# First attention of a two-block kernel: TensorE issues the next head's scores ahead of this head's transposes

## The chip, the cores and the metric

One NeuronCore of one Trainium2 chip runs the whole program. The metric is the device time of one execution in microseconds. Five engines matter: TensorE (PE, with its weight loads as PEld), VectorE (DVE), ScalarE (ACT), the DMA engines, and SyncE (SP), which issues the transfers.

## What is computed

Two transformer blocks on 512 tokens of width 1024, all in float32. The first has a feed-forward part, a mixer with 16 attention heads of width 64, and a second feed-forward part. The second block adds 16 meta tokens and has a gated linear attention, a latent attention and a mixture of 64 experts. The change lies in the mixer of the first block, whose 16 heads are of two kinds:

```python
def stick_breaking_attention(q, k, v):            # heads 0 to 7
    z = q @ k^T * scale
    log_beta = log_sigmoid(z)
    log_keep = where(mask, log_sigmoid(-z), 0.0)  # mask: key before query
    later = lax.cumsum(log_keep, axis=3, reverse=True) - log_keep
    w = where(mask, exp(log_beta + later), 0.0)
    out = w @ v

def forgetting_attention(q, k, v, log_f_cum):     # heads 8 to 15, q and k rms-normed
    z = q @ k^T * scale + log_f_cum[queries] - log_f_cum[keys]
    p = softmax(where(mask, z, -inf))             # mask: key up to query
    out = p @ v
```

## The kernel before

The heads are worked one after another, in a loop written out by hand for each engine; semaphores tie the engines together, and every engine takes its instructions in the order in which they are written. Queries and keys are in four blocks of 128, and only the ten blocks on and under the diagonal are computed (1280 columns in all).

On TensorE one pass of the loop over h (line 1025) has four steps:

- `turn(h)` (line 941) waits until the weights of head h are ready (`s_p`), transposes the ten 128x128 blocks of them into the PSUM banks 3, 4 and 5 and signals `s_pt`.
- `scores(h + 1)` (line 925) multiplies the queries and keys of the next head into the PSUM banks 0, 1 and 2 and signals `s_z`. It waits for the pair's queries and keys: `s_qc` and `s_kc` for the heads 0 to 7, the normed ones (`s_qn`, line 2084, and `s_fm`) from head 8.
- `head_out(h)` (line 950) multiplies the values with the transposed weights. It waits for `s_ptc`, which counts the two copies of the transposes out of PSUM: bank 3 by DVE (`turned_out`, line 2061), banks 4 and 5 by ACT (line 1593).
- a projection of a later pair of heads: `second_half` (line 989) after an even head, `first_half` (line 969) after an odd one. At heads 13 and 14 part of the output projection (`mix`, line 1001) stands in their place, and after head 15 comes the rest of it (line 1053).

On ACT one pass (line 1590) is: copy of the transposes, then for the next head either `softplus_log` (lines 1563 to 1568) and later `stick_weights` (line 1572), or `forget_exp` (line 1578), with copies of projections between them.

On DVE one pass (line 2103) is: copy of the transposes, then for the heads up to 7 `head_copy(h)` (lines 2073 and 2074) and `log_weights(h + 1)` (lines 2033 to 2041, signals `s_zz`); from then on `masked_max(h + 1)` (lines 2048 and 2051), `head_copy(h)` and `forget_probs(h + 1)`. After even heads from 6 on `normed(p + 1, ...)` (line 2082) makes the queries and keys of the next pair of forgetting heads. `head_copy` signals `s_o`, for which the projections into bank 6 wait.

The PSUM banks 0 to 2 hold the scores of one head at a time: those of head h + 1 may be written once those of head h have been read for the last time, by line 2041 in the heads 0 to 7 (`s_zz`) and by line 1578 in the others (`s_e`).

Of the kernel before, what the change touches and what calls it, by code (L numbers as in the profile page):

```python
# [128 lines left out]
def build(nc, a, out):  # L129
    ctx = ExitStack()  # L130
    with ctx:
# [3 lines left out]
        def sem(name):  # L135
            return ctx.enter_context(nc.semaphore(name))
# [49 lines left out]
        N_HEAD = 16  # L186
# [60 lines left out]
        s_zz = sem("log_weights_ready")  # L247
        s_mx = sem("max_ready")
        s_e = sem("exp_ready")
# [202 lines left out]
        def unit_psum(n):  # L452
            b = 2 * (n % 2)
            _, _, m, wide, _ = UNITS[n]
            return ps[0:m, b:b + 2, 0:TOK // 2] if wide else ps[0:m, b, :]
# [295 lines left out]
        def _(pe):  # L751
# [173 lines left out]
            def scores(h):  # L925
                p, hh = h // 2, h % 2
                if p < 4:
                    pe.wait_ge(s_qc, p + 1)
                    pe.wait_ge(s_kc, p + 1)
                    q, k = qb[p % 2][hh * HD:(hh + 1) * HD, :], kb[p % 2][hh * HD:(hh + 1) * HD, :]  # L930
                else:
                    pe.wait_ge(s_qn, 2 * (p - 4) + 2)
                    pe.wait_ge(s_fm, h - 7)
                    q, k = qF[p % 2][hh], kF[p % 2][hh]
                for t in range(4):
                    n = P * (t + 1)
                    b, at = Z_AT[t]
                    last = mm(ps[:, b, at:at + n], q[:, t * P:(t + 1) * P], k[:, 0:n], start=True, stop=True)  # L938
                last.then_inc(s_z, 1)

            def turn(h):
                pe.wait_ge(s_p, h + 1)
                for (q, k), b in BLOCK_AT.items():
                    at = TILE_AT[q] + k * P
                    dst = ps[:, 3, b * P:(b + 1) * P] if b < 4 else \
                        ps[:, 4 + (b - 4) // 3, (b - 4) % 3 * P:(b - 4) % 3 * P + P]
                    last = nc.tensor.transpose(dst, buf2[:, at:at + P], ident)  # L947
                last.then_inc(s_pt, 1)

            def head_out(h):  # L950
                p, lo = h // 2, h % 2 * HD
                pe.wait_ge(s_vc, p + 1)
                pe.wait_ge(s_ptc, 2 * h + 2)
                if h < 14:
                    if h % 2:
                        pe.wait_ge(s_vc, p + 2)
                    elif p + 1 < 4:
                        pe.wait_ge(s_qc, p + 2)
                    else:
                        pe.wait_ge(s_kc, p + 2)  # L960
                else:
                    pe.wait_ge(s_wp, 2 if h == 14 else 5)
                for two in HEAD_TURNS:
                    for half, (q, k) in enumerate(two):
                        last = mm(ps[half * HD:(half + 1) * HD, 6, q * P:(q + 1) * P], vt[p % 2][:, k, lo:lo + HD],
                                  PT[:, BLOCK_AT[q, k], :], start=(k == 0), stop=(k == q))
                last.then_inc(s_pv, 1)

            def first_half(n, heads):
                pe.wait_ge(filled[PAIR_SLOT[n]], pair_have[n])  # L970
                if n < 4:
                    pe.wait_ge(s_qc if n == 1 else s_kc, 1 if n == 1 else n)
                    project(n, 1, 7, 0, 4)
                    if heads:
                        pe.wait_ge(s_o, heads + 1)
                    project(n, 0, 6).then_inc(s_q, 1)
                else:
                    if n == 4:
                        pe.wait_ge(s_kc, 4)
                    else:  # L980
                        pe.wait_ge(s_qln, 2 * (n - 4))
                    project(n, 0, 7).then_inc(s_q, 1)
                    pe.wait_ge(s_o, heads + 1)
                    project(n, 1, 6).then_inc(s_k, 1)
                    pe.wait_ge(s_qsq, 2 * (n - 4) + 1)
                    pe.wait_ge(s_qc, n + 1)
                    mm(ps[:, 7, :], const("head_ones"), eb[:, 0, :], start=True, stop=True).then_inc(s_qss, 1)

            def second_half(n, heads):
                if n < 4:  # L990
                    project(n, 1, 7, 4, KC).then_inc(s_k, 1)
                else:
                    pe.wait_ge(s_qsq, 2 * (n - 4) + 2)
                    pe.wait_ge(s_qln, 2 * (n - 4) + 1)
                    mm(ps[:, 7, :], const("head_ones"), eb[:, 1, :], start=True, stop=True).then_inc(s_qss, 1)
                pe.wait_ge(s_o, heads + 1)
                values(n, 6)
# [3 lines left out]
            def mix(d, bank, f0, f1):  # L1001
                for f in range(f0, f1):
                    if f == 7:
                        pe.wait_ge(s_o, N_HEAD + 1)
                    last = mm(ps[:, bank, :], wo[f // 4][:, f % 4, d * P:(d + 1) * P], oT[:, f, :], start=(f == f0), stop=(f == f1 - 1))  # L1005
                return last
# [17 lines left out]
            pe.wait_ge(s_f1, 1)  # L1024
            for h in range(N_HEAD):
                p = h // 2
                turn(h)
                if h + 1 < N_HEAD:
                    scores(h + 1)
                else:  # L1030
                    pe.drain().then_inc(freed[0], 1)
                head_out(h)
                if h % 2 and p + 2 < N_PAIR:
                    first_half(p + 2, h + 1)
                elif not h % 2 and p + 1 < N_PAIR:
                    second_half(p + 1, h + 1)
                elif h < 15:
                    if h == 13:
                        for n, s in enumerate((4, 5)):
                            pe.wait_ge(filled[s], u.take(s, 1)[0] + 16)  # L1040
                    for d in range(3 * (h - 13), 3 * (h - 13) + 3):
                        bank = 7 - (d % 3) % 2
                        if bank == 6:
                            pe.wait_ge(s_o, h + 2)
                        elif d:
                            pe.wait_ge(s_wp, d if d == 3 else d - 1)
                        else:
                            pe.wait_ge(s_qln, 8)
                        mix(d, bank, 0, 4).then_inc(s_wo, 1)
# [187 lines left out]
            for un in range(GH * NT):  # L1237
                h, t = un // NT, un % NT
# [1234 lines left out]
```

## Time and profile before

| what | value |
|---|---|
| median of 3 runs | 2472.19 us (2471.54 to 2479.42) |
| the profiled execution | 2473.32 us, its span 2471.3 us |
| PE, DVE, ACT busy over the span | 88%, 39%, 20% |
| loop over the 16 heads on TensorE | about 507 to 755 us |

The profile is one execution. Its span runs from the first to the last instruction. A group of instructions is named by engine and line, with `out<-in` by the program's names, the shapes and the type; in the timeline the first two columns are start and length in us, and the note in brackets is the idle time of the engine just before, with what ended it.

### The profile page before, as it was taken

What the parts mean: (1) busy time and instruction counts of PE and PEld (TensorE: products, weight loads), DVE (VectorE), ACT (ScalarE), POOL (GpSimd) and SP (SyncE); (2) the same over time, 40 slices, a digit from 0 to 9 for tenths busy, and PEclk for the clock granted to TensorE, in tenths of its full rate; (3) what the DMA queues carried; (4) which work ended last, traced back from release to release, by engine and by line L of the source; (5) the groups of instructions that cost most, each with busy time, mean ns of one, the idle gap of its engine ahead of it and who ended that gap; (6) DMA issues with size and microseconds to landing.
All of it is one profiled execution on the core that took longest, in us unless ns stands there. A gap on an engine that the chain in (4) does not pass through costs nothing.

```text
span 2471.3 us, 34403 instructions
## 1 busy us (share of the span) xinstructions
PE 2185.4 (88%) x14459; PEld 1530.6 (62%) x14459; DVE 971.9 (39%) x1715; ACT 499.1 (20%) x1029; POOL 0.2 (0%) x4
## 2 busy tenths in 40 slices
PE   8999999999999999999999997777777777777776
PEld 5888888766564888888654655444444444444443
DVE  3777653154443444453313525323222222222223
ACT  3111100244323111100221311111111111111112
POOL 0000000000000000000000000000000000000000
PEclk8999999999999999999999998988988898998988
DMA  7565721411202224221401033999999999999997
GB/s 276 170 227 182 247 94 47 102 30 48 94 1 68 69 85 133 68 94 47 146 14 69 1 158 125 421 428 428 428 429 428 428 429 429 429 429 429 429 429 300
DMA packets 149364, 549.04 MB, mean 222 GB/s; under 512 B 8320, under 2 KB 101776, under 8 KB 123552
## 3 DMA queue, kind: packets, MB, share of 16 engines
q1 hardware_dynamic: 149280, 547.82, 56.3%
q8 instruction: 65, 1.06, 0.2%
q14 instruction: 19, 0.16, 0.0%
HBM read 545.70 MB, written 2.10 MB: 222 GB/s over the span
## 4 chain that ended last, share of the span: by engine, by line
PE 62%; DMA 31%; DVE 4%; ACT 1%; issue 1%; SPq 1%; ACTq 0%; PEldq 0%; DVEq 0%; PEld 0%
DMA slots<-in_expert_w_up 29%; PE ps L824 18%; PE ps L867 11%; PE ps L1358 7%; PE ps L914 4%; PE ps L1005 2%; PE ps L1084 2%; PE ps L1279 2%; PE ps L920 2%; DMA slots<-in_w_mod 2%; PE ps L938 1%; PE ps L1079 1%; PE ps L1082 1%; PE ps L1224 1%; PE ps L947 1%
## 5 line engine op out<-in xcount | busy, mean ns | idle before, releaser
L1358 PE MATMUL ps<-slots,xT 128*32 128x256 f32 x4052 | 296.4, 455 | 195.8 <-DMA slots<-in_expert_w_up 175.7
L1358 PEld LDWEIGHTS ps<-slots,xT 128*32 128x32 f32 x4052 | 155.0, 130 | 324.3 <-DMA slots<-in_expert_w_up 183.9
L824 PE MATMUL ps<-hT,slots 128*128 128x256 f32 x1408 | 314.1, 382 | 3.7 <-ACT hT L1478 3.4
L824 PEld LDWEIGHTS ps<-hT,slots 128*128 128x128 f32 x1408 | 268.4, 191 | 42.8 <-issue 3.8
L824 PE MATMUL ps<-slots 128*128 128x256 f32 x1056 | 238.0, 382 | 5.5 <-DVE slots L1882 5.5
L824 PEld LDWEIGHTS ps<-slots 128*128 128x128 f32 x1056 | 201.1, 191 | 33.5 <-issue 6.3
L2392 DVE COPY hT<-ps 128x128 f32<-128x128 f32 x64 | 18.5, 289 | 419.1 <-PE ps L1365 419.1
L2398 DVE TENSOR_TENSOR big<-ps,big 128x512 f32<-128x512 f32 x128 | 88.3, 691 | 222.9 <-PE ps L1391 222.9
L1376 PE MATMUL ps<-slots,hT 128*32 128x256 f32 x2048 | 123.8, 381 | 30.6 <-DVE hT L2392 30.6
L1752 ACT ACTIVATE xT<-ps 32x256 f32<-32x256 f32 x256 | 95.9, 374 | 261.6 <-PE ps L1376 259.4
L1746 ACT ACTIVATE big<-ps 32x256 f32<-32x256 f32 x128 | 47.8, 373 | 400.9 <-PE ps L1358 400.2
L1391 PE MATMUL ps<-xT,hT 128*128 128x512 f32 x256 | 123.5, 618 | 3.5 <-DVE big L2398 1.9
L867 PE MATMUL ps<-big,slots 128*128 128x256 f32 x528 | 116.6, 379 | 0.0
L1324 PEld LDWEIGHTS ps<-xT,big 128*128 128x128 f32 x960 | 108.3, 192 | 6.2 <-issue 6.2
L1324 PE MATMUL ps<-xT,big 128*128 128x128 f32 x960 | 111.2, 277 | 0.0
L867 PEld LDWEIGHTS ps<-big,slots 128*128 128x128 f32 x528 | 100.3, 190 | 13.6
L1376 PEld LDWEIGHTS ps<-slots,hT 128*32 128x32 f32 x2048 | 72.1, 109 | 58.5 <-issue 34.1
L914 PE MATMUL ps<-hT,slots 128*128 128x512 f32 x240 | 105.8, 596 | 0.0
L1943 DVE SCALAR_TENSOR_TENSOR xT<-ps,small,xT 128x256 f32<-128x256 f32 x56 | 27.1, 483 | 169.1 <-PE ps L867 169.1
L1391 PEld LDWEIGHTS ps<-xT,hT 128*128 128x128 f32 x256 | 39.5, 188 | 81.0 <-DVE big L2398 64.8
L1463 ACT ACTIVATE tmp<-xT 128x512 f32<-128x512 f32 (+1 forms) x32 | 20.1, 633 | 290.7 <-DVE xT L1943 254.6
L914 PEld LDWEIGHTS ps<-hT,slots 128*128 128x128 f32 x240 | 44.8, 190 | 54.6 <-issue 54.5
(364 smaller groups left out, 2596.3 us busy)
## 6 DMA issues: line engine op xcount, KB each, us to landing
slots<-in_expert_w_down SPq DMA_DIRECT2D x64, 2048.0 KB, 25.0
slots<-in_expert_w_gate SPq DMA_DIRECT2D x63, 2048.0 KB, 18.5
slots<-in_expert_w_up SPq DMA_DIRECT2D x63, 2048.0 KB, 23.0
slots<-in_w_mod SPq DMA_DIRECT2D x18, 2048.0 KB, 12.0
slots<-in_w_gate SPq DMA_DIRECT2D x22, 1024.0 KB, 5.5
slots<-in_w_up SPq DMA_DIRECT2D x22, 1024.0 KB, 8.1
slots<-in_w_down SPq DMA_DIRECT2D x8, 2816.0 KB, 10.5
slots<-in_w_in SPq DMA_DIRECT2D x24, 512.0 KB, 5.8
```

The source lines that it names most:

```text
L824: last = mm(bank[:, g], lhs[:, g, k], rhs[:, k], start=(first and g == 0 and k == 0), stop=(k == 3), skip_group_check=True)
L867: last = mm(bank, lhs[:, f], rhs[:, f], start=(first and f == 0), stop=(f == N_ITEM - 1), skip_group_check=True)
L914: last = mm(ps[:, bank, :], pair_w[p][:, k, m, :], hT[:, k, META:TOK], start=(k == 0), stop=(k == KC - 1))
L920: last = mm(ps[:, bank, t * P:(t + 1) * P], hT[:, k, META + t * P:META + (t + 1) * P], pair_w[p][:, k, 2, :], start=(k == 0), stop=(k == K ...
L1005: last = mm(ps[:, bank, :], wo[f // 4][:, f % 4, d * P:(d + 1) * P], oT[:, f, :], start=(f == f0), stop=(f == f1 - 1))
L1084: last = mm(ps[0:m, b, :], w2(it)[:, k, c0:c0 + m], hT[:, k, META:TOK], **flags)
L1324: last = mm(flat[:, 2048 + k * P:2048 + (k + 1) * P], u2[:, t, k * P:(k + 1) * P], hot[:, t, :], start=(t == 0), stop=(t == NT - 1))
L1358: last = mm(ps[at:at + CAP, j, 0:256], xsT[:, k, i * CAP:(i + 1) * CAP], w[g][k][:, 256 * h:256 * (h + 1)], start=(k == 0), stop=(k == KC ...
L1376: last = mm(ps[g * CAP:(g + 1) * CAP, 2 + j, 0:256], hid[j][:, c, :], w[:, c, g * 256:(g + 1) * 256], start=(c == 0), stop=(c == 3))
L1391: mm(ps[:, 4 + n % 2, :], gate_rows[:, n // 2, :], ys[:, n % 2 * 512:(n % 2 + 1) * 512], start=True, stop=True).then_inc(s_cmb, 1)
L1752: last = av(ys[i * CAP:(i + 1) * CAP, g * 256:(g + 1) * 256], ps[g * CAP:(g + 1) * CAP, 2 + i % 2, 0:256], ACT.Copy)
L2398: v.tensor_tensor(h2[:, t, g * 512:(g + 1) * 512], ps[:, 4 + g, :], h2[:, t, g * 512:(g + 1) * 512], ALU.add).then_inc(s_sum, 1)
```

## The change

Inside the loop, the next head's scores are issued ahead of this head's transposes instead of behind them. They get a wait of their own, for the last reading of this head's scores. The drain that frees the memory of queries and keys after the last head stays behind the last transposes.

```diff
             for h in range(N_HEAD):
                 p = h // 2
+                if h + 1 < N_HEAD:
+                    pe.wait_ge(*((s_zz, h + 1) if h < 8 else (s_e, 4 * (h - 7))))
+                    scores(h + 1)
                 turn(h)
-                if h + 1 < N_HEAD:
-                    scores(h + 1)
-                else:
+                if h + 1 == N_HEAD:
                     pe.drain().then_inc(freed[0], 1)
                 head_out(h)
```

## Rows read from the trace of the kernel before

**Rows 1.** The page: busy time, the DMA line of the 40 slices, the chain.
```profile
PE 2185.4 (88%) x14459; PEld 1530.6 (62%) x14459; DVE 971.9 (39%) x1715; ACT 499.1 (20%) x1029; POOL 0.2 (0%) x4
...
DMA  7565721411202224221401033999999999999997
...
PE 62%; DMA 31%; DVE 4%; ACT 1%; issue 1%; SPq 1%; ACTq 0%; PEldq 0%; DVEq 0%; PEld 0%
```
**Rows 2.** Waits, 480 to 806 us: waiter, releaser, us in total, times, longest.
```profile
PEld ps L947 <- ACT big L1572: 2.8, 3, 1.9
PE ps L920 <- DVE big L2074: 3.5, 3, 1.2
```
**Rows 3.** Timeline, head 1 (start us, length us, engine, line, shapes).
```profile
522.90 1.31 PE L947 MATMUL ps<-cst,big 128*128 128x128 f32 x10
...
524.14 2.42 PE L938 MATMUL ps<-slots 64*128 64x128 f32 x8
524.25 0.81 ACT L1593 ACTIVATE big<-ps 128x768 f32<-128x768 f32 x1 [0.82 <-PE ps L947]
...
526.49 1.31 PE L965 MATMUL ps<-big 128*64 128x128 f32 x20
```
**Rows 4.** Timeline, head 15, the only one without scores behind its transposes.
```profile
751.18 1.25 PE L947 MATMUL ps<-cst,big 128*128 128x128 f32 x10
...
752.47 0.81 ACT L1593 ACTIVATE big<-ps 128x768 f32<-128x768 f32 x1 [9.03 <-PE ps L947]
...
753.38 1.31 PE L965 MATMUL ps<-big 128*64 128x128 f32 x20 [0.95 <-ACT big L1593]
```
**Rows 5.** Timeline of PE alone, heads 6 and 7.
```profile
607.91 1.31 PE L965 MATMUL ps<-big 128*64 128x128 f32 x20
...
610.18 7.41 PE L920 MATMUL ps<-slots,hT 128*128 128x128 f32 x64
619.32 1.31 PE L947 MATMUL ps<-cst,big 128*128 128x128 f32 x10 [1.73 <-ACT big L1572]
620.97 2.42 PE L938 MATMUL ps<-slots 72*128 72x128 f32 x8 [0.34 <-DVE slots L2082]
623.32 1.31 PE L965 MATMUL ps<-big 128*64 128x128 f32 x20
```
**Rows 6.** Timelines of ACT and of DVE, head 7's softplus to head 8's operands.
```profile
608.01 0.81 ACT L1565 ACTIVATE big<-ps 128x768 f32<-128x768 f32 x1 [1.28 <-PE ps L938]
...
619.40 1.51 DVE L2082 SCALAR_TENSOR_TENSOR slots<-tmp,cols,eb 64x512 f32<-64x512 f32 x2
```
**Rows 7.** Timelines of PE and of DVE, head 8.
```profile
639.26 1.25 PE L947 MATMUL ps<-cst,big 128*128 128x128 f32 x10
640.35 2.32 PE L938 MATMUL ps<-slots 72*128 72x128 f32 x8
642.61 1.31 PE L965 MATMUL ps<-big 128*64 128x128 f32 x20
...
646.14 7.41 PE L920 MATMUL ps<-slots,hT 128*128 128x128 f32 x64 [1.17 <-DVE big L2074]
...
640.55 0.69 DVE L2067 COPY big<-ps 128x512 f32<-128x512 f32 x1 [9.95 <-PE ps L947]
642.72 0.89 DVE L2048 TENSOR_TENSOR ps<-ps,cst 128x128 f32<-128x128 f32 x4 [1.47 <-PE ps L938]
```
**Rows 8.** Waits of the DMA queue of SP, 480 to 1560 us.
```profile
SPq L697 <- DVE hT L2263: 99.7, 1, 99.7
```
**Rows 9.** Timeline of PE, the first matmuls of the second feed-forward part that waited.
```profile
806.23 2.05 PE L824 MATMUL ps<-slots 128*128 128x256 f32 x4 [5.13 <-DVE slots L1882]
```
**Rows 10.** Windows: stretch, length, PE, PEld, DVE, ACT, POOL busy, PEclk, DMA share, GB/s.
```profile
808.00:810.00 2.00, 2.00 (x6) 1.57 (x5) 2.00 (x3) 0.00 (x0) 0.00 (x0) 0.50 0.00 0
...
812.00:814.00 2.00, 2.00 (x11) 1.75 (x10) 0.56 (x2) 0.43 (x1) 0.00 (x0) 1.00 0.00 0
708.00:722.00 14.00, 12.72 (x102) 10.46 (x102) 8.37 (x20) 5.05 (x13) 0.00 (x0) 1.00 0.01 1
```

## The prediction

> **What bounds the kernel now.** I read the page first, for which resource sets the end. TensorE is busy 88% of the span, the chain that ended last is 62% TensorE and 31% DMA, and the DMA line of the slices is full only in the last third [rows 1]. So the kernel has two regimes: TensorE paces everything up to about 1545 us, and the transfers of the expert weights pace the rest. The attention that is changed lies in the first regime. Its heads take from 507 to 755 us. What starts the second regime is not free of it: the queue of SP waits 99.7 us for work of the second attention before it may ask for the first expert [rows 8], so a delay in the first attention reaches the end one for one.
>
> Next I read the waits inside the attention, to see how much TensorE idles there, since that is all that a new order could fill. It is little. Before its transposes (L947) TensorE waits three times for the exponential of the weights (L1572), 2.8 us in all, of which one is 1.9 us [rows 2]; that one is head 7, where the matmuls idle 1.73 us, with 0.34 us more before the scores of head 8 [rows 5]. Before the values projection (L920) it waits three times for the copy of a head's output (L2074), 3.5 us in all, at the heads 8, 10 and 12 [rows 2]. Everywhere else one group of matmuls starts as the one before it ends.
>
> Last I read the timeline of single heads, to see what hides what. In head 1 the transposes start at 522.90 and the scores at 524.14; ACT copies the transposes out of PSUM from 524.25 for 0.81 us, while the scores run to 526.49, and then the output matmuls (L965) start with no gap [rows 3]. The scores are the cover of the copy. Head 15 has no scores behind its transposes, and shows the copy without cover: transposes at 751.18, copy at 752.47, output matmuls at 753.38, with 0.95 us idle before them [rows 4].
>
> **The change, part by part.** No instruction is added or removed but 15 waits. The order within a head turns from transposes, scores, output into scores, transposes, output. Fourteen heads now idle as head 15 does, and head 7 does so too.
>
> *An ordinary head of the first kind (0 to 6).* From the start of the transposes to the start of the output it took 3.59 us in head 1 [rows 3]. Now it takes the scores, 526.49 - 524.14 = 2.35 us, and then what head 15 takes, 753.38 - 751.18 = 2.20 us [rows 4], together 4.55 us. That is 1.0 us more, seven times: +7.0 us. The bounds of the exposed copy are 0.81 us (the copy alone, without any hand-over) and 1.17 us (the longest idle that a hand-over to TensorE ended among the later heads, [rows 7]); I take the 0.95 us, as it is the same instructions in the same engines.
>
> *What these heads give back.* Two of the three waits for L1572 are short, 2.8 - 1.9 = 0.9 us together [rows 2], part of which is the ordinary distance between two weight loads. The exponential now has the 2.35 us of the scores as cover, so they go. I take 0.4 us, between 0 and 0.9. What is late next is the copy already counted. The added wait is not late: it asks only for L2041, which ends before the exponential begins.
>
> *Head 7.* Here the moved scores meet another wait. Scores of head 8 need the normed queries and keys (L2082), which DVE makes after the log weights of head 7 [rows 6]. Behind the waiting scores TensorE now has queued the transposes of head 7, whose weights have long been ready; ACT, DVE and the output of head 7 wait for those. Reckoned from the output matmuls of head 6 (607.91) [rows 5]: the softplus used to start 0.10 us behind them (608.01) and L2082 ends at 619.40 + 1.51 = 620.91, which is 12.90 us later [rows 6]. Now the softplus follows the ACT copy and so starts about 0.15 us ahead of the output (copy 0.91 us ahead of it [rows 4], for 0.81 us, the next instruction some 0.05 us early). So L2082 ends 12.75 us after the output of head 6 starts, the scores begin 0.06 us later (620.97 against 620.91), take 2.35 us (623.32 - 620.97), and transposes and copy 2.20 us: 17.36 us. It was 623.32 - 607.91 = 15.41 us [rows 5]. So +1.95 us, the old 1.73 and 0.34 us of waiting already set against it. TensorE idles about 3.1 us in one piece here: the values projection ends at 617.59 + 1.0 and the scores start at 620.91 - 0.15 + 1.0 on the same clock.
>
> *Heads 8, 10 and 12.* Two parts of the exposed copy fall where TensorE waited anyway. What matters is the DVE chain: copy of the transposes, masking and maximum, copy of the output, then L920. The transposes start 2.26 us later (642.61 - 640.35), the DVE copy 1.29 us behind them (640.55 - 639.26) at 642.81, and the masking right behind its 0.69 us at about 643.45, where it used to start at 642.72 [rows 7]. From there nothing changes, so L920 starts about 0.75 us later. The output matmuls and the small product behind them end before that. Three times: +2.25 us, between 3 x 0.69 and 3 x 1.1.
>
> *Heads 9, 11, 13 and 14.* From transposes to output took 642.61 - 639.26 = 3.35 us [rows 7] and now takes 2.26 + 2.20 = 4.46 us: 1.1 us, four times, +4.4 us. The copy of the output is needed only behind a projection of seven us (3.5 us at heads 13 and 14), which covers its delay. Head 15 is as it was.
>
> *Queues.* SP gets no instruction and no wait more, POOL has none in this part. The loads for the pairs and for the next feed-forward part are released by TensorE's drains, which move with it; TensorE never waits for them here [rows 2].
>
> **The sum.** 7.0 - 0.4 + 1.95 + 2.25 + 4.4 = +15.2 us. The profiled execution is 2473.32 us (span 2471.3 us and 2.0 us around it) and would be 2488.5 us. It stands 1.1 us over the median of the runs, 2472.19 us, so the median would be 2487.4 us, 0.6% up.
>
> **Rivals.**
>
> *The clock falls at head 7.* The 3.1 us of idling is longer than any in the attention now; gaps of 1.2 us leave the granted clock at 1.00, as from 708 to 722 [rows 10]. After 5.13 us of idling, up to 806.23 [rows 9], the clock was 0.50, the lower level of 1.2 GHz, still from 808 to 810, with TensorE working: 6 matmuls in those 2 us, and 11 in the 2 us from 812 at 1.00 [rows 10]. Half of the time from 806.23 to 810 was lost, 1.9 us. It would give 2487.4 + 1.9 = 2489.3 us. For it: a gap between one that keeps the clock and one that loses it. Against it: it is nearer in time to the first. Chance 12%. The Trainium skill, "TensorE: Matmul & The Clock Gate", section Part 1: The HAM clock gate, has the array's clock halved after idling and given back after steady work; rows 9 and 10 agree in both directions.
>
> *The early scores pay (not slower).* The scores head the longest chain of a head: softplus, log weights, exponential, transposes. If this chain paced the heads, starting it ahead of the transposes would shorten every head, and the copies would fall into time in which TensorE waits anyway. The waits to be filled are 0.4 + 1.73 + 0.34 + 3.5 = 6.0 us [rows 2, 5], which would give 2466.2 us. It decides where the exposed copy costs under 6.0 / 14 = 0.4 us a head. Head 15 speaks against it with 0.95 us, and so does that TensorE waits in front of only three of 16 transposes. Chance 4%.
>
> *The delay is taken up later.* If the expert stream started by its own pace, the end would move by less: half of the sum gives 2479.8 us. Rows 8 speak against it. Chance 6%.
>
> **How the numbers follow.** The forecast has 78%. About 0.3% (7.4 us) is what a measurement of this kernel can tell from no change. Slower by more: forecast and clock, 90%. Within it: most of the other two, 9%. Faster by more: 1%, as even all the waits together are only 6.0 us. For the range: the exposed copies at 0.7 us (no longer than DVE's 0.69 us copy) take 14 x 0.25 = 3.5 us and a little for the shift behind it, so 2482.5 us at the low end; 0.2 us more for each, 2.8 us, with the clock's 1.9 us, gives 2492.1, say 2492.0 us.
>
> **What would show it.** Idle of about 0.95 us before L965 in nearly all heads, released by the ACT copy, 15 us in all against 0.9 us; the waits for L1572 gone; one wait of about 3.1 us before the scores of head 8, released by L2082; the waits before L920 shrunk from 1.17 to about 0.8 us; the loop over the heads about 15 us longer and every later stage as long as before. The prediction is wrong if the copy costs clearly less than 0.9 us where it lies open, if the scores of another head wait too, or if the later stages change.

## The result and the profile after

The changed kernel takes 2492.99 us (median of 5 runs, 2491.85 to 2493.57); the kernel before, run beside it, takes 2473.28 us. The ratio is 1.0070, with a 95% interval of 1.0054 to 1.0087: slower, by 19.7 us between the medians, where 15.2 us were forecast. The profiled execution takes 2492.31 us with a span of 2490.3 us, 19.0 us more than before.

The page of the changed kernel, busy time and chain. Work is the same, so the added time is waiting:

```profile
PE 2191.4 (88%) x14459; PEld 1534.0 (62%) x14459; DVE 971.7 (39%) x1715; ACT 499.0 (20%) x1029; POOL 0.2 (0%) x4
...
PE 61%; DMA 31%; DVE 4%; issue 2%; ACT 1%; SPq 1%; ACTq 0%; PEldq 0%; DVEq 0%; PEld 0%
```

TensorE's waits in the changed kernel, 480 to 826 us (waiter, releaser, us in total, times, longest us). Lines from 1025 on have moved down by one:

```profile
PE ps L965 <- issue: 14.2, 15, 0.9
...
PE ps L938 <- DVE slots L2083: 3.1, 1, 3.1
PE ps L920 <- DVE big L2075: 2.2, 3, 0.8
...
PE ps L938 <- issue: 1.8, 7, 0.3
PE ps L965 <- ACT big L1594: 0.9, 1, 0.9
```

Against [rows 2]: the wait for L1572 is gone, the one before L920 has shrunk from 3.5 to 2.2 us, and 15 waits before the output matmuls have come, 0.95 us each. The trace puts them down to "issue" and not to the ACT copy. But they are as long as the one in head 15, which it does put down to the copy; in head 1 the copy below ends at 526.07 + 0.81 = 526.88 us and the output matmuls start 0.10 us behind it, as they do in head 15; and an experiment below takes the waits away by covering the copy. The wait of 3.1 us before the scores of head 8 is there too.

The timeline in head 1, with the copy by ACT (answers to [rows 3]), and of TensorE in head 15 (to [rows 4]):

```profile
522.39 2.39 PE L938 MATMUL ps<-slots 64*128 64x128 f32 x8 [0.26 <-issue]
524.72 1.31 PE L947 MATMUL ps<-cst,big 128*128 128x128 f32 x10
526.07 0.81 ACT L1594 ACTIVATE big<-ps 128x768 f32<-128x768 f32 x1 [3.30 <-PE ps L947]
...
526.98 1.31 PE L965 MATMUL ps<-big 128*64 128x128 f32 x20 [0.95 <-issue]
...
772.30 1.31 PE L965 MATMUL ps<-big 128*64 128x128 f32 x20 [0.95 <-ACT big L1594]
```

The same timeline from head 6 to head 8 (answers to [rows 5] and [rows 7]):

```profile
614.18 1.31 PE L965 MATMUL ps<-big 128*64 128x128 f32 x20 [0.95 <-issue]
...
616.44 7.41 PE L920 MATMUL ps<-slots,hT 128*128 128x128 f32 x64
626.98 4.25 PE L938 MATMUL ps<-slots 72*128 72x128 f32 x8 [3.12 <-DVE slots L2083]
631.02 2.34 PE L947 MATMUL ps<-cst,big 128*128 128x128 f32 x10
634.31 2.40 PE L965 MATMUL ps<-big 128*64 128x128 f32 x20 [0.95 <-issue]
...
651.80 2.32 PE L938 MATMUL ps<-slots 72*128 72x128 f32 x8
653.96 1.26 PE L947 MATMUL ps<-cst,big 128*128 128x128 f32 x10
656.16 1.31 PE L965 MATMUL ps<-big 128*64 128x128 f32 x20 [0.95 <-issue]
...
659.28 7.41 PE L920 MATMUL ps<-slots,hT 128*128 128x128 f32 x64 [0.75 <-DVE big L2075]
```

Behind the 3.12 us of idling the groups are longer: scores 4.25 us, transposes 2.34 us, output 2.40 us, where the same groups take 2.32, 1.26 and 1.31 us one head later. The windows of that stretch show why (PEclk is the third column from the right):

```profile
626.00:627.00 1.00, 0.02 (x1) 0.06 (x1) 0.86 (x2) 0.00 (x0) 0.00 (x0) 1.00 1.14 345
627.00:628.00 1.00, 1.00 (x4) 0.86 (x5) 0.00 (x0) 0.00 (x0) 0.00 (x0) 0.68 1.18 316
628.00:630.00 2.00, 2.00 (x4) 1.01 (x3) 0.00 (x0) 0.00 (x0) 0.00 (x0) 0.50 1.20 291
...
637.00:638.00 1.00, 1.00 (x2) 0.33 (x2) 0.77 (x3) 0.80 (x4) 0.00 (x0) 0.70 1.02 410
```

The granted clock is at its lower level, 0.50 or 1.2 GHz, from about 627.4 to 637.6 us, just behind the idling.

From here on "length" is the time from the start of the scores of head 0 to the start of the output matmuls of head 15. It was 753.38 - 487.48 = 265.90 us and is 772.30 - 485.65 = 286.65 us: +20.75 us. The span grew by 19.0 us because the work ahead of these scores happened to be 1.83 us shorter in this execution; from the output of head 15 to the end it is 1718.0 us, against 1717.9 us before. So all of the cost arises in the loop and arrives at the end unchanged.

### The profile page after: what moved, and what is told of

Same layout as the page of the kernel before. It is cut to its first block, busy times and chain, and to the rows that moved or that the text cites. A ratio compares the mean times of both kernels' runs of the same rounds, so it can differ in the third digit from the quotient of the medians.

```text
span 2490.3 us, 34403 instructions
## 1 busy us (share of the span) xinstructions
PE 2191.4 (88%) x14459; PEld 1534.0 (62%) x14459; DVE 971.7 (39%) x1715; ACT 499.0 (20%) x1029; POOL 0.2 (0%) x4
## 4 chain that ended last, share of the span: by engine, by line
PE 61%; DMA 31%; DVE 4%; issue 2%; ACT 1%; SPq 1%; ACTq 0%; PEldq 0%; DVEq 0%; PEld 0%
DMA slots<-in_expert_w_up 28%; PE ps L824 17%; PE ps L867 11%; PE ps L1359 7%; PE ps L914 4%; DMA slots<-in_w_mod 2%; PE ps L1005 2%; PE ps L1085 2%; PE ps L1280 2%; PE ps L920 2%; PE ps L938 2%; PE ps L1080 1%; PE ps L1083 1%; PE ps L1225 1%; DVE acc L1836 1%
## 5 line engine op out<-in xcount | busy, mean ns | idle before, releaser
L824 PE MATMUL ps<-hT,slots 128*128 128x256 f32 x1408 | 314.4, 382 | 4.1 <-ACT hT L1479 3.4
L824 PEld LDWEIGHTS ps<-hT,slots 128*128 128x128 f32 x1408 | 268.6, 191 | 43.4 <-issue 3.8
L824 PE MATMUL ps<-slots 128*128 128x256 f32 x1056 | 237.8, 382 | 5.3 <-DVE slots L1883 5.3
L824 PEld LDWEIGHTS ps<-slots 128*128 128x128 f32 x1056 | 200.9, 191 | 33.2 <-issue 6.0
L867 PE MATMUL ps<-slots 128*128 128x256 f32 x352 | 78.6, 379 | 0.0
```

The source lines that it names most:

```text
L824: last = mm(bank[:, g], lhs[:, g, k], rhs[:, k], start=(first and g == 0 and k == 0), stop=(k == 3), skip_group_check=True)
L867: last = mm(bank, lhs[:, f], rhs[:, f], start=(first and f == 0), stop=(f == N_ITEM - 1), skip_group_check=True)
```

## The experiments

My theory after the result: each reordered head pays its open copy, head 7 pays for the normed operands, and the low clock behind head 7 adds some 4 us. The rivals: the clock falls for another cause, or the price is that of the order and not of the copy.

**Everything but head 7** (against the changed kernel).

```diff
-                if h + 1 < N_HEAD:
+                early = h + 1 < N_HEAD and h != 7
+                if early:
                     pe.wait_ge(*((s_zz, h + 1) if h < 8 else (s_e, 4 * (h - 7))))
                     scores(h + 1)
                 turn(h)
+                if h + 1 < N_HEAD and not early:
+                    scores(h + 1)
```

> Length is counted from the start of the scores of head 0 to the start of the output of head 15: 265.90 us before, 286.65 us with the change (+20.75 us). Theory (each reordered head pays its open copy, and head 7 pays for the wait on L2082 and for the lower clock behind it): with head 7 alone in the old order the heads 0 to 6 cost 8.1 us, the heads 8 to 14 6.4 us, head 7 gives 0.25 us back, so +14.2 us, and the granted clock stays at 1.00 through the attention. Rival (the clock falls because TensorE idles a little in every head, wherever head 7 stands): a low stretch is still there and the length is +18 us or more.

Measured: length 280.07 us, +14.17 us, clock 1.00 in the whole attention, ratio 1.0054 (1.0036 to 1.0073). As forecast by the theory. The 14 gaps of 0.95 us did not lower the clock here, and head 7 alone is worth 6.6 us.

**Head 7 alone** (the same edit with `early = h == 7`).

> Only head 7 has the new order. Theory: TensorE idles 3.1 us ahead of the scores of head 8, which adds 2.0 us, and the clock falls to 0.50 behind it as in the changed kernel, which adds 4.3 us: +6.3 us. Rival (the single wait is not enough, the clock falls only behind seven heads with gaps of 0.95 us): the clock stays at 1.00 and the length is +2.0 us.

Measured: length 274.15 us, +8.25 us, ratio 1.0017 (1.0002 to 1.0033). TensorE's timeline at head 7:

```profile
620.55 4.44 PE L938 MATMUL ps<-slots 72*128 72x128 f32 x8 [3.43 <-DVE slots L2086]
...
628.07 2.40 PE L965 MATMUL ps<-big 128*64 128x128 f32 x20 [0.95 <-issue]
```

The fall comes without any other reordered head, so the rival is out. The idling is 3.43 us, not 3.12, as head 6 in its old order starts the softplus 0.31 us later against its output (0.11 us behind the start of it, not 0.20 us ahead). By the working of the prediction the wait costs 1.95 + 0.3 = 2.25 us, so the clock costs an estimated 6.0 us here, where 4.3 us were forecast: it was low for over 13 us, from 621 to 634 us, well into the projection. The ratio over ten executions is worth only some 4 us (0.5 to 8 us), so this one profile need not be the usual case.

**Products in the wait of head 7** (against the changed kernel). Three products with a result that is overwritten are put into the idle time.

```diff
                     pe.wait_ge(*((s_zz, h + 1) if h < 8 else (s_e, 4 * (h - 7))))
+                    if h == 7:
+                        for k in range(3):
+                            mm(ps[:, 4, :], ident, hT[:, k, META:TOK], start=True, stop=True)
                     scores(h + 1)
```

> The changed kernel with three products of 128x512 into the idle bank 4 ahead of the scores of head 8 (their result is overwritten by the transposes), so that TensorE works some 2.6 of the 3.1 us. Theory (the idling lowers the clock): clock 1.00, scores of head 8 back at about 2.3 us from 4.25 us, length 20.75 - 4.3 = +16.4 us. Rival (the matmuls of head 7 are slow for another reason, such as the transfers that start at 624 us): they stay slow and the length stays at +20.7 us.

```profile
624.35 2.84 PE L1031 MATMUL ps<-hT,cst 128*128 128x512 f32 x6
627.31 2.42 PE L938 MATMUL ps<-slots 72*128 72x128 f32 x8
629.57 1.26 PE L947 MATMUL ps<-cst,big 128*128 128x128 f32 x10
631.77 1.31 PE L965 MATMUL ps<-big 128*64 128x128 f32 x20 [0.95 <-issue]
```

A window of the same stretch (granted clock 1.00, DMA share 1.20):

```profile
628.00:630.00 2.00, 2.00 (x10) 1.18 (x9) 0.00 (x0) 0.00 (x0) 0.00 (x0) 1.00 1.20 290
```

Measured: length 282.19 us, +16.29 us, clock 1.00, ratio 1.0059 (1.0042 to 1.0077). The groups of head 7 are back at their full speed although the transfers run beside them all the same. So it was the low clock that made them slow, and it cost 286.65 - 282.19 = 4.46 us in the profiled execution of the changed kernel. That the products kept the clock up rests on this one profile; the ratio does not tell this kernel from the changed one.

**The open copy in the old order.** One wait is added to the kernel before.

```diff
                 turn(h)
                 if h + 1 < N_HEAD:
+                    pe.wait_ge(s_ptc, 2 * h + 2)
                     scores(h + 1)
```

> The kernel before, old order, with one wait for the copies of the transposes put between transposes and scores. Theory (the price of the new order is the copy that lies open, 0.95 us and 0.06 us of transition): 15 heads pay 1.0 us, +15.2 us, clock 1.00. Rival (the price is in the order itself, in where the scores stand against the softplus chain, and the copy would be hidden by the chain): well under 8 us.

Measured: length 290.43 us, +24.5 us, ratio 1.0080 (1.0055 to 1.0104). The ordinary heads did as forecast: from output to output the heads 0 to 1 and 1 to 2 take 16.75 and 16.15 us against 15.78 and 15.19 us, so 0.97 and 0.96 us more. But the sum missed by 9 us. Most of it is the clock, an estimated 7.7 us by comparing each head that has a fall with its like that has none. It is low behind head 7 (about 628 to 638 us), and for about 3.4 us each in the heads 3, 10 and 14, where nothing but the gap at the transposes comes right before it: 0.90 us in the heads 3 and 14, 1.16 us in head 10. The rest is that the even heads from 6 to 12 wait 1.16 us and not 0.90 us: ACT is busy with the norms of the next pair (L1562) when their transposes end, and the copy starts later. Head 3, timeline and windows:

```profile
555.22 1.31 PE L947 MATMUL ps<-cst,big 128*128 128x128 f32 x10
557.42 2.62 PE L938 MATMUL ps<-slots 64*128 64x128 f32 x8 [0.90 <-ACT big L1594]
559.98 2.40 PE L965 MATMUL ps<-big 128*64 128x128 f32 x20
```

```profile
558.00:559.00 1.00, 1.00 (x5) 0.70 (x4) 0.00 (x0) 0.00 (x0) 0.00 (x0) 1.00 1.17 332
559.00:560.00 1.00, 1.00 (x4) 0.04 (x3) 0.00 (x0) 0.00 (x0) 0.00 (x0) 0.76 1.19 289
560.00:562.00 2.00, 2.00 (x21) 1.98 (x20) 0.00 (x0) 1.88 (x3) 0.00 (x0) 0.50 1.10 271
```

So the clock can fall with a gap of 0.90 us as the longest of the head, while eight other heads with the same gap kept it in this execution.

**The heads 0 to 6 alone** (`early = h < 7`).

> The new order in the heads 0 to 6 alone, the old one from head 7 on. Theory (each head pays its open copy): these seven heads add 8.1 us, head 7 gives back 0.3 us since its softplus starts that much earlier against the output of head 6, the rest is as before: +7.8 us from the start of the scores of head 0 to the start of the output of head 15, clock 1.00.

Measured: length 273.67 us, +7.77 us, ratio 1.0031 (1.0018 to 1.0045). As forecast; with the 6.4 us of the heads 8 to 14 it gives the 14.17 us of the run without head 7.

**The copy covered by the projection** (against the heads 0 to 6 alone). The part of the next projection that goes into bank 7 moves between transposes and output; `part` 0 is that part, `part` 1 the rest. The call sites:

```diff
                 turn(h)
...
+                if early:
+                    first_half(p + 2, h + 1, 0) if h % 2 else second_half(p + 1, h + 1, 0)
                 head_out(h)
+                rest = 1 if early else None
                 if h % 2 and p + 2 < N_PAIR:
-                    first_half(p + 2, h + 1)
+                    first_half(p + 2, h + 1, rest)
                 elif not h % 2 and p + 1 < N_PAIR:
-                    second_half(p + 1, h + 1)
+                    second_half(p + 1, h + 1, rest)
```

> As heads_0_6, but the part of the projection that goes into bank 7 (3.5 us in the heads 0 to 4, 6.9 us in head 5, one product of 1.0 us in head 6) is issued between the transposes and the output of each of these heads, so the copy lies beside matmuls again while scores stay ahead of transposes. Theory (the open copy is the price, not the order): the 0.95 us gaps before L965 are gone in these heads, and 0.1 to 0.2 us of transition a head is left: +0.5 to +1.5 us. Rival (scores ahead of transposes cost something by themselves, for instance by starting the softplus chain later against TensorE's work): +5 us or more.

Measured: length 273.80 us, +7.90 us, ratio 1.0023 (1.0009 to 1.0037). The number is the one of the rival (+5 us or more), not of the theory. But the timeline of head 0 shows another reason than the order:

```profile
507.41 2.42 PE L938 MATMUL ps<-slots 64*128 64x128 f32 x8
509.76 1.31 PE L947 MATMUL ps<-cst,big 128*128 128x128 f32 x10
510.91 3.60 PE L914 MATMUL ps<-hT,slots 128*128 128x512 f32 x8
514.43 1.31 PE L965 MATMUL ps<-big 128*64 128x128 f32 x20
516.71 7.41 PE L920 MATMUL ps<-slots,hT 128*128 128x128 f32 x64 [0.96 <-DVE big L2092]
```

The gap before L965 is gone, and one as long stands behind it: the projection had been the cover of the copy of the output (L2073 and L2074 in the kernel before), and cannot cover both as one piece.

**The cover split in two.** In the heads 0 to 5 (`early = h < 6`) half of that part goes ahead of the output and half behind it. One of three such lines, against the run before:

```diff
-                    project(n, 1, 7, 0, 4)
+                    project(n, 1, 7, 2 if part == 1 else 0, 2 if part == 0 else 4)
```

> New order in the heads 0 to 5, with one half of the projection into bank 7 (1.7 us; 3.5 us in head 5) between the transposes and the output of a head and the other half behind the output. In heads_0_6_cover the whole of it went in between: the copy of the transposes was hidden, and TensorE idled 0.96 us right behind the output instead, waiting for the copy of the output (L2073, L2074), which that projection had hidden before. Theory (two copies of about 0.95 us each want a cover of their own, and the order itself costs only the transition of 0.1 to 0.2 us a head): both gaps are gone, +0.7 to +1.3 us over the six heads. Rival (the scores ahead of the transposes cost some 1.1 us a head wherever the copies lie): +6 us or more.

```profile
522.88 2.39 PE L938 MATMUL ps<-slots 64*128 64x128 f32 x8 [0.31 <-issue]
525.21 1.31 PE L947 MATMUL ps<-cst,big 128*128 128x128 f32 x10
526.35 1.88 PE L914 MATMUL ps<-hT,slots 128*128 128x512 f32 x4
528.17 1.31 PE L965 MATMUL ps<-big 128*64 128x128 f32 x20
529.41 8.85 PE L914 MATMUL ps<-hT,slots 128*128 128x512 f32 x20
```

Measured: no gap but the 0.31 us ahead of the scores is left in head 1. From the start of the scores of head 0 to the output of head 6, which has the old order, it is 121.32 us against 120.43 us before: +0.9 us for six heads, as forecast, where the same heads cost 6.9 us with the copy open. The ratio is 1.0000 (0.9986 to 1.0013). So the order itself costs 0.15 us a head and the open copy the rest.

The length is 270.08 us and not 266.8 us, for a reason that the edit has no part in. At head 7, in the old order and with the wait of [rows 5], the clock fell this time (0.50 from 622 to 628 us, about 3.3 us lost):

```profile
619.83 1.31 PE L947 MATMUL ps<-cst,big 128*128 128x128 f32 x10 [1.72 <-ACT big L1591]
621.49 4.64 PE L938 MATMUL ps<-slots 72*128 72x128 f32 x8 [0.34 <-DVE slots L2101]
```

**One product in the wait** (`range(1)` in place of `range(3)`), and the same kernel a second time.

> As fill_7 with one product in place of three, so that TensorE idles about 2.2 us ahead of the scores of head 8. Theory (the clock was lost by the 3.1 us of idling, and 2.2 us is near the 2.0 us that leave it at 1.00 before the second feed-forward part): clock 1.00 and +16.3 us, as with three products. Rival (a gap of 2.2 us with the gap of 0.95 us behind it is enough to lose the clock): a low stretch behind head 7, +19 us or more.

> The kernel with one product in the wait, once more. It fell behind 1.8 us of idling at head 7, while the kernel before keeps the clock at 1.7 us there. If that depends on the work, the fall is there again and the length is 285.4 us; if it depends on the moment, it may be absent and the length 282.2 us.

Scores of head 8 in the first and in the second execution:

```profile
628.82 4.64 PE L938 MATMUL ps<-slots 72*128 72x128 f32 x8 [1.83 <-DVE slots L2086]
```

```profile
625.38 2.90 PE L938 MATMUL ps<-slots 72*128 72x128 f32 x8 [1.83 <-DVE slots L2086]
```

Measured: lengths 285.43 us (ratio 1.0062, 1.0038 to 1.0087) and 283.69 us (one execution). The idling was 1.83 us, not 2.2 us, and the theory that it would keep the clock is wrong. The fall cost 3.2 us in one execution and 1.5 us in the other, with the same work and the same idling.

**Both kernels once more.**

> The changed kernel once more. If the fall of the clock behind head 7 belongs to its work (3.1 us of idling among short groups), it is there again and the length is 286 to 287 us. If it is a matter of chance, as the runs of one kernel that differ by some 10 us together with their mean clock (2471.3 us at 0.956, 2484.6 us at 0.951) suggest, the length is 282.3 us in an execution without it, or more than 287 us with falls at other heads.

> The kernel before once more, for its own falls of the clock. If they depend on the moment, a second profile shows a different set of low stretches, in the attention at head 7 (265.9 us without, 269 us or more with one) or in another stage; if they depend on the work alone, the length is 265.9 us again.

Measured: the changed kernel has a length of 285.36 us, with the idling of 3.11 us and the fall behind it again, now worth 285.36 - 282.19 = 3.2 us (the length is 0.6 us under the forecast); ratio 1.0066 (1.0049 to 1.0083). Its two profiles show the fall at head 7 and nowhere else in the loop. The kernel before has 265.89 us and no fall in the loop, as in its first profile. But outside the loop its falls are at other places. TensorE waits 1.98 us for L1478 twice, ahead of L1012 and of L824. In the first profile the clock fell behind the first of the two (0.50 from 466 to 468 us) and was 1.00 behind the second:

```profile
464.32 8.89 PE L1012 MATMUL ps<-hT,slots 128*128 128x256 f32 x32 [1.98 <-ACT hT L1478]
...
793.84 7.26 PE L824 MATMUL ps<-hT,slots 128*128 128x256 f32 x32 [1.98 <-ACT hT L1478]
```

```profile
466.00:468.00 2.00, 2.00 (x6) 1.55 (x6) 2.00 (x8) 2.00 (x5) 0.00 (x0) 0.50 0.48 117
...
794.00:796.00 2.00, 2.00 (x10) 1.41 (x10) 2.00 (x7) 2.00 (x5) 0.00 (x0) 1.00 0.00 0
```

In the second profile of the same kernel it is the other way round (1.00 from 466 to 468 us, 0.50 from 794 to 796 us):

```profile
464.12 7.98 PE L1012 MATMUL ps<-hT,slots 128*128 128x256 f32 x32 [1.98 <-ACT hT L1478]
...
792.72 8.83 PE L824 MATMUL ps<-hT,slots 128*128 128x256 f32 x32 [1.98 <-ACT hT L1478]
```

The expectation for one product had taken 2.0 us of idling to leave the clock at 1.00, from the second of these places alone. At 1.98 us of idling the same work keeps or loses the clock from one execution to the next. The wait ahead of L1012 is in all 14 profiles of this case, and the clock fell behind it in nine of them.

**A version that beats both.** The trace of before shows a gap that neither order closes: L920 waits for the copy of the output, which stands behind the masking on DVE [rows 7]. At the even heads from 8 on the two are swapped in the kernel before.

```diff
                 if n >= 8:
+                    if not h % 2:
+                        head_copy(h)
                     if n < N_HEAD:
                         masked_max(n)
-                    head_copy(h)
+                    if h % 2:
+                        head_copy(h)
```

> The kernel before with one swap on DVE at the heads 8, 10, 12 and 14: the copy of the head's output (L2073, L2074) ahead of the masking and maximum of the next scores. Theory (TensorE waits 1.17 us before L920 for that copy, which stands behind the masking on DVE, and nothing needs the masking early): the copy ends about 1.1 us earlier, the waits before L920 shrink to about 0.1 us, and the attention is 3.3 us shorter than before, faster than both kernels. Rival (the softmax chain of the next head becomes late by the 2 us that the masking moves back and TensorE waits for it before the transposes): no gain.

TensorE at head 8:

```profile
641.65 1.31 PE L965 MATMUL ps<-big 128*64 128x128 f32 x20
...
643.92 7.41 PE L920 MATMUL ps<-slots,hT 128*128 128x128 f32 x64
```

Measured: length 262.25 us, -3.65 us; 2470.81 us against 2474.34 us, ratio 0.9982 (0.9967 to 0.9996). The three waits are gone; at head 14, where there was none, the swap costs 0.16 us. It is faster than the kernel before by 0.2%, which is less than the 0.3% that the prediction took as the least that can be told from no change, and the interval excludes 1 only just. Against the changed kernel the two ratios make 0.9%.

## Why the prediction was right in direction and too low in size

The median of 2492.99 us lies 1.0 us over the end of the range (2492.0 us); the measured ratio applied to the median that the prediction started from, 2472.19 x 1.0070 = 2489.5 us, lies within it. Both are over the forecast of 2487.4 us. Term by term, in lengths; the column without the fall is the run with three products in the wait:

| term | forecast | changed kernel | without the fall |
|---|---|---|---|
| heads 0 to 6 | +6.6 us | +8.10 us | +8.10 us |
| head 7 | +1.95 us | +4.72 us | +1.80 us |
| heads 8 to 14 | +6.65 us | +7.93 us | +6.39 us |
| sum | +15.2 us | +20.75 us | +16.29 us |

- *The open copy.* Right: 0.95 us of idling in all 15 heads, at no head other than expected. With the copy covered again the cost went from 6.9 to 0.9 us over six heads.
- *Ordinary heads of the first kind.* Too low: 1.15 to 1.17 us a head, not 1.0. Scores behind a projection start 0.10 to 0.15 us later than transposes do (in the odd heads with 0.26 us of idling before them; the row of seven such waits has the scores of head 0 too, which wait as long in the kernel before), and from transposes to output it takes 526.98 - 524.72 = 2.26 us, where head 15 has 2.20 us. The prediction timed the groups and took the transition between them as nothing.
- *What these heads give back.* Wrong: nothing came back for the 0.4 us. The row in [rows 2] is one of weight loads. Head 2 went from 15.19 to 16.35 us like its neighbours, so its matmuls had not been late.
- *Head 7.* Right without the clock: the scores waited 3.12 us for L2082, and 1.95 us were forecast for 1.80 us. The softplus starts 0.20 us ahead of the output, where the prediction had 0.15 us. Its working of the 3.1 us moves L2082 by 0.15 us where its own numbers ask for 0.25 us; the sum does not rest on that.
- *Heads 8 to 14.* Right within 0.3 us without the clock, 6.65 against 6.39 us. The wait before L920 shrunk to 0.75 us.
- *Nothing later changes.* Right: 1718.0 us from the output of head 15 to the end against 1717.9 us.
- *The clock.* This is the step that failed. The forecast gave the fall behind head 7 a chance of 12% and priced it at 1.9 us. Both profiles of the changed kernel have it, at 4.5 and 3.2 us. The chance was too low because the prediction set 1.2 us, which keeps the clock, against 5.13 us, which loses it, and took 3.1 us as nearer to the first. The profile of before had a closer row: 1.98 us of idling at 464.32 us, with the clock at 0.50 behind it, which the prediction did not look at. The other runs show the clock lost at 1.8, at 1.7 and even at 0.90 us. The price was too low because it was read from a stretch with 3.8 us of work at the low clock (806.23 to 810 us), while behind head 7 the clock stayed low for 10 us in the first profile and 7 us in the second. Why it stays low longer there is not shown; head 7 goes on with short groups and another gap of 0.95 us, where the other stretch had steady work. The Trainium skill, "TensorE: Matmul & The Clock Gate", section Part 1: The HAM clock gate, describes the two levels that are seen here and a fall after idling; the runs agree in that.

The rival that the early scores pay is out: no head got shorter, and the best that covering both copies gave was the time of before. The rival that the delay is taken up later is out by the 1718.0 us.

What stays open is what decides at a given gap whether the clock falls. The same wait of 1.7 us at head 7 kept it in both profiles of the kernel before and in the version that beats both, and lost it in the runs with the open copy in the old order and with the split cover; the same 0.90 us lost it at two heads of one execution and kept it at the others. How often the changed kernel falls at head 7 is known from two profiles alone.

## What to carry to other kernels

When two groups of matmuls change places, ask for each copy out of PSUM which group lay beside it, and price the copy by a place in the trace where it already lies open: this gave 0.95 us a head and was exact. A group that covers one copy may not be moved to cover another without being split, since the gap only moves. And where a change leaves TensorE idle for more than it did, read the clock behind every gap of the whole trace, not of the changed part alone, and expect a second profile to differ. Add the low clock at the price of a stretch like the one behind it, and give it a real share of the range even for gaps of one or two microseconds.

## What the runs showed of the hardware that I had not expected

The granted clock fell to 0.50 (1.2 GHz) behind idling as short as 0.90 us between transposes and scores, for about 3.4 us, and behind 1.7 to 3.4 us of idling at head 7, for up to 13.7 us. Its price there was between 1.5 and 6.0 us, and differed between executions of one kernel (3.2 and 1.5 us). Two executions of the kernel before lost it behind different ones of two equal gaps of 1.98 us.

It often fell after work had begun again: with the idling over at 626.98 us, the clock was 1.00 until 627 and 0.50 from 628 us, and in head 3 of the open copy it fell about 2.1 us after the gap. So the groups behind a gap pay for it. It is not always so: within the 5.13 us of idling that ended at 806.23 us [rows 9] the clock was already at 0.50 from 804 to 806 us.
